# Loading and splitting the expert biases earlier, in the buffer of the first layer's transposed tokens

### What does this kernel compute?

```python
x  = x + gate1 * ((sigmoid(g_A) * y_A + sigmoid(g_B) * y_B) @ w_out)
h2 = rms_norm(x, norm2_g) * (1 + scale2) + shift2
logits = h2 @ router_w + router_b
top_v, top_i = top_k(logits, 4); comb = one_hot(top_i) weighted by softmax(top_v)
for e in range(32):
    gt = minimum(h2 @ w_gate[e] + b_gate[e], 7)
    up = clip(h2 @ w_up[e] + b_up[e], -7, 7)
    hid = (up + 1) * gt * sigmoid(1.702 * gt)
    y = y + comb[:, e] * (hid @ w_down[e] + b_down[e])
x = rms_norm(x + gate2 * y, normf_g)
```

### What was edited?

The raw biases, the down bias and a copy of `gate2` move from the second half of `GAB_t` to `hT_t`. GpSimd issues their loads after the first `yb` tile instead of after the last `z` block. VectorE computes `scale2b` before the z blocks, does the first subtraction after the third z block and the second after the last, and the product of down bias and gate ahead of the normalization. ScalarE does all five copies ahead of the normalization. TensorE does the first tile's identity sums (`begin_sum(0)`) between the logits of the two token tiles, and the small warming products are placed and counted otherwise.

```diff
--- before.py
+++ after.py
@@ -226,9 +226,9 @@
         h2T = GAB_t[:, 0:2048].rearrange("p (k t) -> p k t", k=KC)
         gate2b, normfb = GAB_t[:, 0:1024], GAB_t[:, 1024:2048]
         xe = GAB_t[:, 2048:4096].rearrange("p (b k s) -> p b k s", b=2, k=KC)
-        biasraw = GAB_t[0:96, 2048:4096]
+        biasraw = hT_t[0:96, :]
         bias3 = norm2b.bitcast(BF16)
-        bdown, gate2r = GAB_t[96:128, 3072:4096], GAB_t[96:128, 2048:3072]
+        bdown, gate2r = hT_t[96:128, 0:1024], hT_t[96:128, 1024:2048]
         OUTe = PR_t[:, 0:1024]
         t1, u_sb, sg, hid = PR_t[:, 1024:1536], PR_t[:, 1536:2048], WG[:, 0:512], WG[:, 512:1024]
         hidT = PR_t[:, 3080:3592].rearrange("p (q s) -> p q s", q=4)
@@ -499,7 +499,7 @@
             pool.wait_ge(sem["y_read"], TT)
             pool.wait_ge(sem["scratch_written"], 16)
             nc.gpsimd.memset(modrow[:, :], 0.0).then_inc(sem["comb_cleared"], 1)
-            pool.wait_ge(sem["z_read"], KC)
+            pool.wait_ge(sem["tile_done"], tile_at("yb", 0))
             for j in range(3):
                 rows = slice(32 * j, 32 * j + 32)
                 pool.dma_start(biasraw[rows, 0:D], A["exp_b_gate"]).then_inc(sem["bias_loaded"], 16)
@@ -623,18 +623,17 @@
             act.wait_ge(sem["bias_loaded"], 16 * 8)
             act.wait_ge(sem["scale2_ready"], 1)
             take(slice(0, 96))
+            act.wait_ge(sem["bias_rest"], 1)
+            take(slice(32, 64))
+            take(slice(64, 96))
+            act.wait_ge(sem["bias_rest"], 2)
+            take(slice(64, 96))
             for a in range(TT):
                 act.wait_ge(sem["ss2_ready"], a + 1)
                 nc.scalar.activation(rstd2[:, a:a + 1], ss2[:, a:a + 1], ACT.Sqrt, bias=eps_rms, scale=1.0 / D).then_inc(sem["rms2_ready"], 1)
-                if a == 0:
-                    act.wait_ge(sem["bias_rest"], 1)
-                    take(slice(32, 64))
-                    take(slice(64, 96))
                 for b in range(2):
                     act.wait_ge(sem["h2T_full"], 2 * a + b + 1)
                     nc.scalar.activation(h2T[:, 4 * b:4 * b + 4, P * a:P * a + P], PS[:, 2 * a + b, :].rearrange("p (k t) -> p k t", k=4), ACT.Copy).then_inc(sem["h2T_read"], 1)
-            act.wait_ge(sem["bias_rest"], 2)
-            take(slice(64, 96))
             act.wait_ge(sem["top_ready"], 1)
             nc.scalar.activation(EX, EX, ACT.Exp).then_inc(sem["top_exp"], 1)
             act.wait_ge(sem["prologue"], 1)
@@ -902,6 +901,14 @@
             read_tiles(AFTER_CHUNKS + 4, len(TILES))
 
 
+            dve.wait_ge(sem["mod_bcast"], 48)
+            dve.wait_ge(sem["norm2_loaded"], 16)
+            V.scalar_tensor_tensor(out=scale2b, in0=scale2b, scalar=1.0, in1=norm2b, op0=ALU.add, op1=ALU.mult).then_inc(sem["scale2_ready"], 1)
+
+            def take_rest(n, rows):
+                dve.wait_ge(sem["bias_part"], (1, 3)[n])
+                V.tensor_tensor(biasraw[rows], biasraw[rows], bias3[rows], ALU.subtract).then_inc(sem["bias_rest"], 1)
+
             za = PR_t[:, 1028:1540].rearrange("p (i t) -> p i t", i=2)
             dve.wait_ge(sem["yf_ready"], 1)
             dve.wait_ge(sem["yb_read"], KC)
@@ -909,23 +916,21 @@
                 dve.wait_ge(sem["z_full"], m + 1)
                 link(V.tensor_tensor(za[:, m % 2, :], PS[:, m % 4, 0:T], GAB[:, m, :], ALU.mult))
                 V.tensor_tensor(zT[:, m, :], za[:, m % 2, :], GAB[:, 8 + m, :], ALU.add).then_inc(sem["z_read"], 1)
-
-
-            dve.wait_ge(sem["mod_bcast"], 48)
-            dve.wait_ge(sem["norm2_loaded"], 16)
+                if m == 2:
+                    take_rest(0, slice(0, 96))
+            take_rest(1, slice(64, 96))
             dve.wait_ge(sem["z_read"], KC)
-            V.scalar_tensor_tensor(out=scale2b, in0=scale2b, scalar=1.0, in1=norm2b, op0=ALU.add, op1=ALU.mult).then_inc(sem["scale2_ready"], 1)
             dve.wait_ge(sem["scale2_ready"], 1)
             in_rows = lambda v: v.rearrange("p (q k) -> p q k", k=KC)
             by_k = lambda v: v.rearrange("p (k q) -> p q k", k=KC)
             shift2k = QK_t[:, 0:1024]
+            link(V.memset(OUTe, 0.0))
+            dve.wait_ge(sem["bias_loaded"], 16 * 8)
+            V.tensor_tensor(OUTe[0:NE, :], bdown, gate2r, ALU.mult).then_inc(sem["prologue"], 1)
             link(V.tensor_copy(by_k(shift2k), in_rows(shift2b)))
-            link(V.memset(OUTe, 0.0))
             mixed = PR_t[:, 1024:2048]
-            def take_rest(n, rows):
-                dve.wait_ge(sem["bias_part"], (1, 3)[n])
-                V.tensor_tensor(biasraw[rows], biasraw[rows], bias3[rows], ALU.subtract).then_inc(sem["bias_rest"], 1)
-
+            dve.wait_ge(sem["prologue"], 1)
+            dve.wait_ge(sem["bias_part"], 4)
             for a in range(TT):
                 for h in range(2):
                     s = slice(512 * h, 512 * h + 512)
@@ -938,18 +943,12 @@
                     if h == 1:
                         V.tensor_tensor(ss2[:, a:a + 1], ss2half[:, a, 0:1], ss2half[:, a, 1:2], ALU.add).then_inc(sem["ss2_ready"], 1)
                     V.tensor_tensor(by_k(h2[:, a, :])[:, q, :], in_rows(x3[:, a, :])[:, q, :], in_rows(scale2b)[:, q, :], ALU.mult)
-                    if a == 1 and h == 0:
-                        take_rest(1, slice(64, 96))
                 dve.wait_ge(sem["rms2_ready"], a + 1)
                 link(V.reciprocal(rstd2[:, a:a + 1], rstd2[:, a:a + 1]))
                 for h in range(2):
                     s = slice(512 * h, 512 * h + 512)
                     V.scalar_tensor_tensor(out=h2[:, a, s], in0=h2[:, a, s], scalar=rstd2[:, a:a + 1], in1=shift2k[:, s],
                                            op0=ALU.mult, op1=ALU.add).then_inc(sem["h2_ready"], 1)
-                if a == 0:
-                    dve.wait_ge(sem["bias_loaded"], 16 * 8)
-                    V.tensor_tensor(OUTe[0:NE, :], bdown, gate2r, ALU.mult).then_inc(sem["prologue"], 1)
-                    take_rest(0, slice(0, 96))
             dve.wait_ge(sem["h2_ready"], 2 * TT)
 
 
@@ -1390,6 +1389,11 @@
                     last.then_inc(sem["mix_done"], 1)
 
 
+            def begin_sum(a):
+
+                for h in range(2):
+                    M.matmul(PS[:, 4 + 2 * a + h, :], ident, x3[:, a, 512 * h:512 * h + 512], start=True, stop=True)
+
             pe.wait_ge(sem["router_loaded"], 32)
             pe.wait_ge(sem["comb_cleared"], 1)
             pe.wait_ge(sem["bias_loaded"], 16 * 8)
@@ -1399,8 +1403,6 @@
                     for k in range(4):
                         last = M.transpose(PS[:, 2 * a + b, P * k:P * k + P], h2[:, a, P * (4 * b + k):P * (4 * b + k) + P], ident)
                     last.then_inc(sem["h2T_full"], 1)
-                if a == 0:
-                    keep_warm(3, 3)
                 for b in range(2):
                     pe.wait_ge(sem["h2T_read"], 2 * a + b + 1)
                     for i in range(2):
@@ -1409,14 +1411,10 @@
                             last = M.matmul(PS[t, 2 * a, 0:NE], h2T[:, k, P * a + 64 * i:P * a + 64 * i + 64], rw[:, k, :],
                                             start=(k == 0), stop=(k == KC - 1))
                 last.then_inc(sem["logits_full"], 1)
-
-            def begin_sum(a):
-
-                for h in range(2):
-                    M.matmul(PS[:, 4 + 2 * a + h, :], ident, x3[:, a, 512 * h:512 * h + 512], start=True, stop=True)
-
-            begin_sum(0)
-
+                if a == 0:
+                    begin_sum(0)
+
+            keep_warm(6, 1)
             pe.wait_ge(sem["chosen_ready"], 1)
             strict = maskU[:, 0, :]
             both = MSK.rearrange("p a e -> p (a e)")
```

### What does the profiler show before the change?

One profiled execution on the slowest core, in us unless ns is written; L12 is line 12 of the kernel. 1 busy time (PEld: TensorE's weight loads), 2 busy tenths in 40 slices (PEclk: granted clock), 3 DMA queues, 4 the chain that ended last, 5 costly groups with the idle time before them and its releaser, 6 DMA issues.

```text
span 1360.5 us, 17902 instructions
## 1 busy us (share of the span) xinstructions
PE 1247.2 (92%) x7727; PEld 714.8 (53%) x7727; DVE 364.5 (27%) x621; ACT 144.7 (11%) x261; POOL 57.9 (4%) x107
## 2 busy tenths in 40 slices
PE   3999999999879999989898898997899999989896
PEld 1887779897445454534444453444445454534442
DVE  1273444546451121111111111121112121211212
ACT  0241300010031000000000000000000000000002
POOL 5000120101100000000000000000000000000000
PEclk9999999999979999999998998999999999999999
DMA  9933533519938999999999999997699999999994
GB/s 337 323 126 124 196 123 115 187 37 356 313 157 350 427 421 426 424 428 423 427 425 423 425 427 425 426 426 313 270 427 424 426 423 424 425 427 426 426 426 204
DMA packets 65693, 467.29 MB, mean 343 GB/s; under 512 B 4231, under 2 KB 6209, under 8 KB 32837
## 3 DMA queue, kind: packets, MB, share of 16 engines
q1 hardware_dynamic: 64324, 461.83, 83.2%
q0 software_dynamic: 1280, 4.21, 0.8%
HBM read 464.96 MB, written 1.06 MB: 343 GB/s over the span
## 4 chain that ended last, share of the span: by engine, by line
PE 68%; DMA 25%; DVE 3%; ACT 2%; issue 1%; POOL 0%; SPq 0%; DVEq 0%
PE PS L1464 25%; DMA ring<-in_exp_w_up 21%; PE PS L1481 13%; PE PS L1178 10%; PE PS L1437 5%; PE PS L1323 3%; PE PS L1445 2%; DMA ring<-in_w_ada 2%; PE PS L1313 2%; DMA GAB_t<-mod_rows 2%; PE PS L1474 1%; PE PS L1123 1%; PE PS L1175 1%; PE PS L1375 1%; PE PS L1466 1%
## 5 line engine op out<-in xcount | busy, mean ns | idle before, releaser
L1464 PE MATMUL PS<-ring,GAB_t 128*64 128x256 f32 (+1 forms) x3072 | 480.2, 462 | 33.7 <-DMA ring<-in_exp_w_up 31.8
L1464 PEld LDWEIGHTS PS<-ring,GAB_t 128*64 128x64 f32 x3072 | 228.6, 140 | 251.1 <-issue 147.2
L1481 PE MATMUL PS<-ring,PR_t 128*64 128x512 f32 x1056 | 241.0, 598 | 18.8 <-ACT PR_t L662 18.1
L1481 PEld LDWEIGHTS PS<-ring,PR_t 128*64 128x64 f32 x1056 | 78.7, 137 | 138.4 <-issue 132.0
L1178 PE MATMUL PS<-hT_t,ring 128*128 128x256 f32 x608 | 136.7, 381 | 0.6 <-DVE hT_t L750 0.6
L1178 PEld LDWEIGHTS PS<-hT_t,ring 128*128 128x128 f32 x608 | 113.5, 190 | 18.2 <-issue 2.5
L1042 DVE TENSOR_SCALAR PR_t<-PS 128x256 f32<-128x256 f32 x64 | 27.2, 425 | 255.3 <-PE PS L1466 255.3
L1036 DVE TENSOR_SCALAR PR_t<-PS 128x512 f32<-128x512 f32 x32 | 22.1, 692 | 248.1 <-PE PS L1466 248.1
L1002 DVE TENSOR_TENSOR PR_t<-PS,GAB_t 64x512 f32<-64x512 f32 x32 | 21.9, 684 | 208.7 <-PE PS L1481 208.7
L1437 PEld LDWEIGHTS PS<-QK_t,hT_t 128*128 128x128 f32 x512 | 58.4, 192 | 12.5 <-issue 12.2
L662 ACT ACTIVATE PR_t<-PS 128x256 f32<-128x256 f32 x64 | 24.6, 384 | 376.6 <-PE PS L1474 376.6
(11 more groups left out here) (294 smaller groups left out, 811.4 us busy)
## 6 DMA issues: line engine op xcount, KB each, us to landing
ring<-in_exp_w_gate SPq DMA_DIRECT2D x64, 2048.0 KB, 31.5
ring<-in_exp_w_down SPq DMA_DIRECT2D x64, 2048.0 KB, 27.8
ring<-in_exp_w_up SPq DMA_DIRECT2D x64, 2048.0 KB, 30.2
ring<-in_w_ada SPq DMA_DIRECT2D x12, 2048.0 KB, 8.6
ring<-in_w_in SPq DMA_DIRECT2D x10, 2048.0 KB, 13.7
ring<-in_w_out SPq DMA_DIRECT2D x2, 2048.0 KB, 11.4
ring<-in_w_branch_b SPq DMA_DIRECT2D x1, 2048.0 KB, 13.7
ring<-in_w_branch_a SPq DMA_DIRECT2D x1, 2048.0 KB, 7.8
```

The costliest lines, as they stand in the source:

```text
L1464: last = M.matmul(o, x[:, s, :], quarters(chunk(slot, s))[:, js, h, :], start=(s == 0), stop=False, tile_position=(0, 64 * h))
L1481: last = M.matmul(PS[64 * h:64 * h + 64, 3, :], hidT[:, q, 64 * f:64 * f + 64], chunk(slot, 4 * (q // 2) + 2 * f + q % 2)[:, 512 * h:512 * ...
```

### How fast was the old version?

| What | Value |
|---|---|
| time, median of 3 runs | 1364.32 us (1363.88 to 1364.66) |
| the profiled execution | 1362.25 us, span 1360.5 us |
| TensorE busy | 1247.2 us, 92% |
| VectorE busy | 364.5 us, 27% |
| ScalarE busy | 144.7 us, 11% |
| GpSimd busy | 57.9 us, 4% |
| HBM read | 464.96 MB; about 425 GB/s in most slices of the expert part |
| chain that ended last | TensorE 68%, DMA 25% |
| VectorE's z products (L910, L911) | 328.66 to 341.56 us, one block each 1.73 us |
| first expert weight load issued | 326.82 us |
| one subtraction of the bias split (L927) | 2.3 us |
| `chosen_ready` work (L962 to L971) for the last token tile | 388.92 to 391.06 us |
| 368 to 394 us | granted TensorE clock 0.67, TensorE busy 13.93 us |

### What did the forecast say?

It took the bias load, not TensorE's arithmetic, to bound the stretch before the gather: 1364.3 - 12.4 (gather sooner) + 1 (average stall in the z blocks) = 1352.9 us, range 1350.0 to 1358.0.

### What happened to the run time?

The kernel now needs 1.2% less time.

| | before | after |
|---|---|---|
| median of the runs | 1364.1 us | 1347.62 us |
| lowest to highest | 1362.41 to 1364.66 us | 1345.32 to 1348.32 us |
| the profiled execution | 1362.25 us | 1348.32 us |
| span of the profile | 1360.5 us | 1346.5 us |

The ratio is 0.9877, with a 95% interval from 0.9866 to 0.9889: faster by 16.8 us (15.1 to 18.3 us by the interval; the two medians differ by 16.5).

A forecast was written before the change was run, and what follows sets the result against it.

The forecast's parts named there:

- What bounded the stretch: Around the output projection: the late bias load, landing at 366.8 us, holds up both token tiles' normalization, not TensorE's arithmetic.
- the second tile alone would remain behind the projection: Behind the output projection: only the second tile's last half remains, 4.1 us to the transposes, so 368.1 + 4.1 = 372.2.
- The lengths of TensorE's pieces: Between projection and gather: first tile's work done near 373.6, second tile's transposes and logits 4.3 us, gather near 381.9.
- The sums out of the chain: Between logits and positions: the identity sums, 3.7 us, no longer stand in the chain of waits.
- The stall in the z blocks: In the z blocks: TensorE may wait for VectorE's subtraction when biases land late; 1 us on average added to the time.
- rule for the stall: In the z blocks: biases landing after about 333.8 us hold TensorE before its eighth block, microsecond for microsecond.
- strongest way to the other side: At the bias load: landing at 346, behind the expert weights, stalls TensorE 12 us, ending at 1365; slower by over 0.2%: 0.03.
- the shift survives whole: In the expert part: weights stream at 425 GB/s to the end, so the gather's 12.4 us should reach the end undiminished.

### Why was the prediction right in direction and too small?

**What bounded the stretch: right.** The forecast said that the normalization of both token tiles waited for the biases. In the kernel before, ScalarE stood at the bias load in its program order until 366.8 us, with the square root of the first token tile's normalization behind it (done at 368.9, although its sum was there at 356.75), and VectorE stood at that root (L939 is the sum, L621 the first copy of the biases, L628 the root, L944 what VectorE does with it):

```profile
356.59 0.16 DVE L939 TENSOR_TENSOR small<-small 128x1 f32<-128x1 f32 x1
...
366.82 1.91 ACT L621 ACTIVATE PR_t<-GAB_t 96x2048 bf16<-96x2048 f32 x1 [50.85 <-DMA GAB_t<-mod_rows]
...
368.64 0.28 ACT L628 ACTIVATE small<-small 128x1 f32<-128x1 f32 x1
368.95 0.16 DVE L944 RECIPROCAL small<-small 128x1 f32<-128x1 f32 x1 [11.24 <-ACT small L628]
```

Then the work on the biases itself stood in the chain of waits, from the product of down bias and gate (L951) to the second subtraction (L927); L1464 is the first gate product:

```profile
370.60 1.22 DVE PR_t L951
...
378.04 2.28 DVE GAB_t L927
...
398.49 7.02 PE PS L1464 x32
```

The second token tile's last half, ready for VectorE at 368.1, was taken up at 380.35 us: 2.5 us of this delay were the copy, the root and the first tile's products, the other 9.7 (370.6 to 380.3) bias work. With the load as late as before (366.5 us) but ScalarE's roots and VectorE's normalization moved ahead of the split, the kernel took 1350.4 us, ratio 0.9916 (0.9892 to 0.994), or 11.5 us less (8.2 to 14.7); by the traces the first gate product came 13.2 us sooner (385.24 against 398.49), where the whole change reaches 15.1 (383.36). That is the main cause of the 16.8 us: two roots of 0.3 us, and the VectorE work of the normalization that needs them or stands behind them, had been placed behind a transfer and 9.7 us of bias work on which they don't depend. By the traces the early load gives the last 1.9 us, because the split's last copy then no longer holds up the experts; the times, with the interval just given, can't fix this share. The Trainium skill, "PSUM — Partial Sum Buffer", section "Engine vs sequencer instructions", says that the queues of ScalarE, VectorE and GpSimd are strictly first in, first out; the trace agrees, with ScalarE idle for 50.85 us ahead of the bias copy while the root behind it had its input for the last 10 of them.

**That the second tile alone would remain behind the projection, 4.1 us: right.** The last quarter's product on VectorE started at 368.07 and the second half of `h2` was under way at 372.2. With only loads and splits moved, TensorE's transposes started at 372.27, against 372.2 forecast.

**The lengths of TensorE's pieces: the step that failed.** The forecast took the second tile's transposes and logits at 4.3 us from the trace of before, where the granted clock was 0.50 (1.2 GHz) after TensorE had been busy for only 1.90 of 10.5 us. The change removes that very wait. At 1.00 (2.4 GHz) they took 2.7 us. For what is left of the first tile behind the projection, transposes, logits and sums, it took 5.5 us (368.1 to 373.6) without giving the parts; they took 4.4 (to 372.5). The logits alone fell from 2.4 us in the trace of before to 1.4, which would account for most of that. So the first tile's sums ended at 372.50 instead of 373.6, the second tile's logits at 375.16 instead of 377.9, and the gather started at 379.15 instead of 381.9, so 15.1 us sooner instead of 12.4. The same kernel as before, with TensorE merely kept busy through its wait by identity products, had a clock of 1.00 throughout and its gather 2.75 us sooner. That shows what the clock does; that it equals the miss is in part luck, since there it was 1.4 us of transposes and logits and 1.4 of sums that no longer outlasted the choice of experts. Its ratio of time, 0.9989 (0.9979 to 1.0), can't bound it as closely. The Trainium skill, "TensorE: Matmul & The Clock Gate", section "What's actually happening", says that the throttled state is the default and that activity releases it; the trace agrees, with 0.50 behind the wait and 1.00 where TensorE was kept busy through it.

**The sums out of the chain: right, but no gain of the new order.** I counted 3.7 us of sums between logits and positions as removed by it. With TensorE's old order put back in the kernel after, the time was 1347.35 us and the gather started at 379.19: at the full clock the sums take 1.98 us, and VectorE's choice of experts, 2.3 us, covers them. Alone in the kernel before, the new order brought the gather 3.6 us forward and the ratio to 0.9986 (0.9976 to 0.9996): 1.7 us through the clock (2.6 us for the second tile's transposes and logits instead of 4.3), 1.4 by the sums, and 0.7 because the biases landed sooner in that execution, less 0.3 for a later start of the second tile's transposes.

**The stall in the z blocks, 1 us on average: right rule for the stall, and a term that came to nothing.** VectorE subtracts after the third z block, so a late landing of the biases stops TensorE ahead of its eighth. They landed at 330.9, ahead of the 333.8 from which TensorE would have waited, and it didn't wait. With the load issued 8.0 us later the landing slipped by 14.4 us, to 345.3, TensorE stood for 12.93 us as the rule gives, and the kernel was no faster than before (0.9997, 0.9985 to 1.001). The rule left out that the clock falls in such a stall: the eighth block then took 3.60 us instead of 1.73. The forecast's strongest way to the other side was thus real (its price was not added up quite right: a landing at 346 us gives 1364, not 1365, by its own sum). The load avoids it by its early place, mostly ahead of the expert weights, which start at 326.8; that the transfers ahead drain there (before the change the queues moved only 12 GB/s from 324.9 to 326.9) may help too, but no run separates the two.

**That the shift survives whole: right within 1 to 3 us.** From the first gate product to the end of the span the kernels took 962.0 us (before) and 963.1 (after), 963.4 both with the normalization first and with TensorE's old order put back, 962.8 with the new order alone, 964.2 with TensorE kept busy and 964.7 with the later load. The expert part, at about 425 GB/s in most of it, thus moves nearly as a block; why it is a little longer in every changed kernel stays open. The Trainium skill, "DMA: Bandwidth & Descriptors", section "Where 436 GB/s comes from", gives 435.2 GB/s as the ceiling of the ports. The trace's 425 (585 to 885 us of the kernel after) lies just below it, while a short stretch (375.2 to 379.1 us) shows 441. The same section of the Trainium skill says that for transfers from HBM the HBM side, about 358 GB/s, is the limit that binds; the 425 measured here, with one core at work, decides against that.

Forecast and result differ by 5.3 us: 2.7 are TensorE's pieces at the other clock, 1.0 the stall that didn't come, and 0.2 the median of before (1364.1 instead of 1364.3). The other 1.4 us are what the medians moved more (16.5) than the gather did in the traces (15.1). The profiled execution of before was 1.85 us below its median and that of after 0.70 above; executions of one kernel lie up to 3.0 us apart in this comparison, and 15.1 is the lower end of the interval, so this rest can't be told from their scatter.

### What carries over to other kernels?

A short operation that others wait for must not stand, in its engine's program order, behind a wait for something it doesn't need, and the same holds for the longer work behind it; moving the roots and the normalization ahead was worth 11.5 us here (8.2 to 14.7) without loading anything sooner. When a change removes a wait of TensorE, the pieces behind the wait must not be priced by their length at the clock that the wait had caused. And an early, in-order use of loaded data in a loop that TensorE depends on is safe only while the load lands ahead of it: issued 8 us later, it landed 14.4 us later, and the whole gain was gone.

### What did the runs show of the hardware?

- The same eight loads of 128 KB landed 9.8 us after the last issue when they were issued at 317.6 to 321.0, 16.2 when issued at 325.7 to 329.1, and 20.5 when issued at 341.8 to 346.3, beside the streaming expert weights.
- While they were on their way beside the expert weights, less was moved in all. In the kernel before (346 to 367 us) the DMA engines moved 290 GB/s at a busy share of 0.93, and with the later load (329 to 345.3 us) 309 GB/s at 1.01; in the kernel after, with no bias load in flight, they moved 434 GB/s at 1.02 (341 to 354 us).
- With the sums ahead of the second tile's transposes in the kernel before, TensorE's granted clock was 0.50 through the first tile's logits and the sums (377.9 to 384.1 us) and 1.00 right behind them (384.1 to 386.8 us). Without the sums there, with 3.4 idle us instead, the same transposes and logits ran at 0.50 (384.5 to 388.8 us). Even slow work just ahead of the critical piece thus made that piece fast.
